# Prompt attention with two heads in turn on TensorE, softmax waits by half heads, and one block in four normalised on GpSimd

### Which function is being tuned?

```
def window_attention(q, k, v, q_pos, k_pos, sinks):     # prompt: n = 4 blocks, each sees itself and the block before
    s = jnp.einsum('bnqkgd,bnskd->bnkgqs', qg, k) * (HEAD_DIM ** -0.5)
    diff = q_pos[:, :, None] - k_pos[:, None, :]
    valid = (diff >= 0) & (diff < WINDOW) & (k_pos[:, None, :] >= 0)
    s = jnp.where(valid, s - slopes * diff, NEG)
    m = jnp.maximum(jnp.max(s, axis=-1, keepdims=True), sink)
    p = jnp.exp(s - m)
    p = p / (jnp.sum(p, axis=-1, keepdims=True) + jnp.exp(sink - m))
    return jnp.einsum('bnkgqs,bnskd->bnqkgd', p, v)
...
x = x + 0.5 * swiglu(rms_norm(x, g1)); q = rms_norm(x, g) @ w_q; x = x + window_attention(q, k, v, ...) @ w_o
x = x + 0.5 * swiglu(rms_norm(x, g2))
```

### What does the change do?

TensorE's scores come in steps: the last two blocks of a head and the first two of the next, alternating; the values of two heads alternate product by product, once for every two heads. Waits between TensorE, VectorE and ScalarE count half heads. The queries are scaled by the negative factor, the bias and the sinks are negated, VectorE takes a minimum in place of a maximum, and the separate multiplication by -1 is gone. VectorE normalises the first three blocks of a head and GpSimd the fourth. VectorE now does, per turn, the second half's minima of head h, the first half's of head h + 1, and then the normalising of head h itself.

```diff
@@ -817,30 +820,46 @@
                 job(j + 1, 3, KD, hid_tile, w=1)
 
             def attention():
-                def scores(h):
-
+                def block_scores(h, b):
                     m, p, g = h // 2, 64 * (h % 2), h // 8
                     b0 = 4 if h % 2 == 0 else 0
-                    if h >= 2:
-                        pe.wait_ge(exp_made, h - 1)
-                    elif h == 0:
+                    lo, hi = max(b - 1, 0) * P, (b + 1) * P
+                    c = (b % 2) * 256 + (0 if b else P)
+                    return nc.tensor.matmul(ps[:, b0 + b // 2, c:c + hi - lo], q_p[p:p + 64, m, b * P:(b + 1) * P],
+                                            kdup[p:p + 64, g, lo:hi], start=True, stop=True)
+
+                def scores(h):
+
+                    if h == 0:
                         pe.wait_ge(std_made, 5)
                         pe.wait_ge(k_dup_made, 1)
-
-                    pe.wait_ge(dve_evac, evac(base["q"] + (m if h != 1 else KD - 2)))
+                    pe.wait_ge(dve_evac, evac(base["q"] + (0 if h == 0 else KD - 2)))
                     for b in range(NBLK):
-                        q = q_p[p:p + 64, m, b * P:(b + 1) * P]
-                        lo, hi = (b - 1) * P, (b + 1) * P
-                        if b == 0:
-                            lo = 0
-                        c = (b % 2) * 256 + (0 if b else P)
-                        ins = nc.tensor.matmul(ps[:, b0 + b // 2, c:c + hi - lo], q, kdup[p:p + 64, g, lo:hi],
-                                               start=True, stop=True)
+                        ins = block_scores(h, b)
                     ins.then_inc(scores_done, 1)
 
+                def scores_first(h):
+                    pe.wait_ge(exp_made, 2 * h - 3)
+                    pe.wait_ge(dve_evac, evac(base["q"] + h // 2))
+                    for b in range(2):
+                        ins = block_scores(h, b)
+                    ins.then_inc(scores_done, 1)
+
+                def scores_step(h):
+
+                    pe.wait_ge(exp_made, 2 * h - 1 if h + 1 < N_HEADS else 2 * h - 2)
+                    if h + 1 < N_HEADS:
+                        pe.wait_ge(dve_evac, evac(base["q"] + (h + 1) // 2))
+                    for b in range(2):
+                        ins = block_scores(h, 2 + b)
+                        if h + 1 < N_HEADS:
+                            ins = block_scores(h + 1, b)
+                    ins.then_inc(scores_done, 1)
+
                 def turn(h):
 
                     pe.wait_ge(prob_ready, h + 1)
+                    pe.wait_ge(last_block_ready, h + 1)
                     if h >= 1:
                         pe.wait_ge(pt_ready, h)
                     for t in range(7):
@@ -848,21 +867,22 @@
                                                   prob[h % 2][:, (t + 1) * P:(t + 2) * P], ident[:, :])
                     ins.then_inc(prob_turned, 1)
 
-                def values(h):
-
-                    m, p, g = h // 2, 64 * (h % 2), h // 8
-                    pe.wait_ge(pt_ready, h + 1)
-                    if h == 0:
+                def values(m):
+
+                    pe.wait_ge(pt_ready, 2 * m + 2)
+                    if m == 0:
                         pe.wait_ge(dve_evac, evac(base["q"] + KD - 1))
-                    if h % 2 == 0 and m >= 2:
+                    if m >= 2:
                         pe.wait_ge(att_ready, m - 1)
+                    g = m // 4
                     for b in range(NBLK):
                         for t in ([0] if b == 0 else [2 * b - 1, 2 * b]):
                             kb = b if t == 2 * b else b - 1
-                            ins = nc.tensor.matmul(ps[p:p + 64, 2 + m % 2, b * P:(b + 1) * P],
-                                                   v_tok[:, kb, 64 * g:64 * g + 64],
-                                                   pt[h % 2][:, t * P:(t + 1) * P],
-                                                   start=t in (0, 2 * b - 1), stop=t == 2 * b)
+                            for a in range(2):
+                                ins = nc.tensor.matmul(ps[64 * a:64 * a + 64, 2 + m % 2, b * P:(b + 1) * P],
+                                                       v_tok[:, kb, 64 * g:64 * g + 64],
+                                                       pt[a][:, t * P:(t + 1) * P],
+                                                       start=t in (0, 2 * b - 1), stop=t == 2 * b)
                     ins.then_inc(pv_done, 1)
 
...
@@ -877,15 +897,16 @@
                     if m == 6:
                         pe.wait_ge(v_tok_made, 1)
                         turn(0)
+                scores_first(2)
                 for h in range(N_HEADS + 1):
                     if h + 2 < N_HEADS:
-                        scores(h + 2)
+                        scores_step(h + 2)
+                    if h == N_HEADS:
+                        sample_scores(0)
+                    if h >= 2 and h % 2 == 0:
+                        values(h // 2 - 1)
                     if 0 < h < N_HEADS:
                         turn(h)
-                    if h == N_HEADS - 1:
-                        sample_scores(0)
-                    if h >= 1:
-                        values(h - 1)
 
 
 
...
@@ -1306,14 +1327,18 @@
                 for m in range(KD - 1):
                     prep_next(base["q"] + m)
                     if m == 4:
-                        exponentials(0)
+                        exponentials(0, 0)
+                        exponentials(0, 1)
+                exponentials(1, 0)
                 for h in range(1, N_HEADS + 1):
                     if h < N_HEADS:
-                        exponentials(h)
+                        exponentials(h, 1)
+                    if h + 1 < N_HEADS:
+                        exponentials(h + 1, 0)
                     q = h - 1
                     act.wait_ge(prob_turned, q + 1)
                     if q >= 2:
-                        act.wait_ge(pv_done, q - 1)
+                        act.wait_ge(pv_done, q // 2)
                     nc.scalar.activation(pt[q % 2][:, 0:512], ps[:, 6, :], ACT.Copy)
                     nc.scalar.activation(pt[q % 2][:, 512:7 * P], ps[:, 7, 0:3 * P], ACT.Copy).then_inc(pt_ready, 1)
                     if h == 1:
@@ -1330,19 +1355,20 @@
                     for h2 in range(2):
                         nc.scalar.activation(sample_place(act_hi, g, h2), sample_part(g, h2),
                                              ACT.Copy).then_inc(o_hi_made, 1)
-            def exponentials(h):
+            def exponentials(h, half):
 
                 b0 = 4 if h % 2 == 0 else 0
                 o = 4 * (h % 2)
                 two_banks = ps[:, b0:b0 + 2, :].rearrange("p a n -> p (a n)")
-                act.wait_ge(max_made, h + 1)
-                nc.scalar.activation(sink_exp[:, o:o + 4], neg_max[:, o:o + 4], ACT.Exp, bias=sinks[:, h:h + 1])
-                if h >= 2:
+                act.wait_ge(max_made, 2 * h + half + 1)
+                if half == 0 and h >= 2:
                     act.wait_ge(prob_turned, h - 1)
-                for b in range(NBLK):
+                if half == 1:
+                    nc.scalar.activation(sink_exp[:, o:o + 4], neg_max[:, o:o + 4], ACT.Exp, bias=sinks[:, h:h + 1])
+                for b in (2 * half, 2 * half + 1):
                     t = slice(256 * b + (0 if b else P), 256 * (b + 1))
                     ins = nc.scalar.activation(prob[h % 2][:, t], two_banks[:, t], ACT.Exp,
-                                               bias=neg_max[:, o + b:o + b + 1],
+                                               bias=neg_max[:, o + b:o + b + 1], scale=-1.0,
                                                accum_out=row_sum[:, o + b:o + b + 1])
                 ins.then_inc(exp_made, 1)
             def sample_exponentials(s):
...
@@ -1916,17 +1944,22 @@
                     if m < KD - 1:
                         prep_next(j)
                     if m == 4:
-                        maximum(0)
+                        maximum(0, 0)
+                        maximum(0, 1)
                     if m == 5:
                         normalise(0)
                     if m == 6:
-                        maximum(1)
+                        maximum(1, 0)
+                        maximum(1, 1)
+                maximum(2, 0)
                 normalise(1)
                 for h in range(2, N_HEADS + 1):
                     if h < N_HEADS:
-                        maximum(h)
-                    if h > 2:
-                        normalise(h - 1)
+                        maximum(h, 1)
+                    if h + 1 < N_HEADS:
+                        maximum(h + 1, 0)
+                    if h < N_HEADS:
+                        normalise(h)
                     if h == 5:
                         prep_next(j0 + KD - 1)
                     if h >= 4 and h % 2 == 0:
@@ -1942,26 +1975,25 @@
                         ins = nc.vector.tensor_tensor(sample_place(act_lo, g, h2), sample_part(g, h2),
```

(54 more changed lines are left out.)

### Where does the old version spend its time?

The page is one execution under the profiler, slowest core; times in us unless marked ns, Lnnn a source line. Parts: engine busy times, 40 slices in busy tenths (PEclk is TensorE's granted clock), DMA queues, the critical chain, the costliest instruction groups (busy, mean ns, idle before and its releaser), DMA issues.

```text
span 1979.2 us, 35186 instructions
## 1 busy us (share of the span) xinstructions
PE 1948.4 (98%) x14489; PEld 1925.6 (97%) x14489; DVE 1404.6 (71%) x2063; ACT 962.2 (49%) x1507; POOL 135.1 (7%) x167
## 2 busy tenths in 40 slices
PE   6999999999999999999999999999999999999998
PEld 6999999999999999999999999999988999999997
DVE  7768568578878677478786784785476786774874
ACT  7535335337756345245564452453265663552542
POOL 0000000002200000000010000000010000000000
PEclk9999999999999999999999999999999999999999
DMA  5546345322235355354333553553200353543541
GB/s 174 156 123 181 97 143 157 106 75 81 80 110 149 98 164 160 104 161 147 107 112 106 176 144 102 151 164 106 85 23 1 96 166 112 160 139 107 166 122 59
DMA packets 80207, 241.12 MB, mean 122 GB/s; under 512 B 9104, under 2 KB 15536, under 8 KB 80032
## 3 DMA queue, kind: packets, MB, share of 16 engines
q1 hardware_dynamic: 65152, 188.31, 27.2%
q0 software_dynamic: 13312, 48.66, 12.8%
q10 hardware_dynamic: 1584, 1.90, 0.3%
HBM read 190.52 MB, written 3.69 MB: 98 GB/s over the span
## 4 chain that ended last, share of the span: by engine, by line
PE 93%; DVE 4%; ACT 2%; issue 1%; DMA 0%; DVEq 0%; ACTq 0%
PE ps L603 49%; PE ps L576 39%; PE ps L837 1%; PE ps L862 1%; PE ps L944 1%; PE ps L847 1%; DVE gw_f L1777 0%; PE ps L702 0%; DVE w_lo L1442 0%; DMA x<-xT 0%; ACT xs_hi L1162 0%; DVE gw L1442 0%; DVE xs_lo L1442 0%; ACT w_hi L998 0%; PE ps L710 0%
## 5 line engine op out<-in xcount | busy, mean ns | idle before, releaser
L603 PE MATMUL ps<-xs_hi,gw 128*128 128x288 f32 x4928 | 993.4, 295 | 16.6 <-DVE gw L1442 15.1
L603 PEld LDWEIGHTS ps<-xs_hi,gw 128*128 128x128 f32 x4928 | 793.7, 188 | 19.1 <-DVE gw L1442 16.7
L603 PE MATMUL ps<-xs_lo,gw 128*128 128x288 f32 x2464 | 727.4, 295 | 0.0
L1442 DVE TENSOR_TENSOR gw<-raw,gw 128x1024 fp32r<-128x1024 f32 (+1 forms) x352 | 382.1, 1091 | 121.0 <-ACT gw L1009 65.0
L603 PEld LDWEIGHTS ps<-xs_lo,gw 128*128 128x128 f32 x2464 | 463.0, 188 | 0.3
L576 PE MATMUL ps<-act_hi,w_hi 128*128 128x288 f32 x1648 | 352.5, 296 | 0.7 <-DVE w_lo L1442 0.7
L576 PE MATMUL ps<-act_lo,w_hi 128*128 128x288 f32 x1648 | 352.7, 296 | 0.0
L576 PE MATMUL ps<-act_hi,w_lo 128*128 128x288 f32 x1648 | 352.5, 295 | 0.0
L998 ACT ACTIVATE w_hi<-raw 128x1024 fp32r<-128x1024 f32 (+1 forms) x140 | 141.2, 1008 | 379.5 <-PE ps L576 375.8
L576 PEld LDWEIGHTS ps<-act_hi,w_hi 128*128 128x128 f32 x1648 | 265.3, 189 | 0.9 <-issue 0.9
L576 PEld LDWEIGHTS ps<-act_lo,w_hi 128*128 128x128 f32 x1648 | 265.4, 189 | 0.0
(11 more groups left out here) (211 smaller groups left out, 2043.7 us busy)
## 6 DMA issues: line engine op xcount, KB each, us to landing
raw<-w_gu SPq DMA_DIRECT2D x176, 512.0 KB, 4.2
raw<-raw POOLq DMA_DIRECT2D x87, 512.0 KB, 4.5
raw<-w_gu SPq DMA_DIRECT2D x87, 256.0 KB, 4.5
raw<-w_dn SPq DMA_DIRECT2D x32, 512.0 KB, 3.7
raw<-w_dn SPq DMA_DIRECT2D x32, 384.0 KB, 3.2
raw<-w_dn SPq DMA_DIRECT2D x32, 320.0 KB, 3.0
raw<-w_rec SPq DMA_DIRECT2D x20, 512.0 KB, 3.3
raw<-w_dn SPq DMA_DIRECT2D x32, 192.0 KB, 3.1
```

The source lines that it names most:

```text
L603: ins = nc.tensor.matmul(ps[:, bank, 0:HT], gv(wt, w)[:, 0, p * P:(p + 1) * P], xb(xt, p, b)[:, 0, :], start=start and i == n == 0, stop=s ...
L1442: nc.vector.tensor_tensor(out, a, b, ALU.subtract).then_inc(made, 1)
```

### How long did it take before?

| | us |
|---|---|
| median of 3 runs (1982.09 to 1982.46) | 1982.27 |
| the profiled execution, its span | 1981.29, 1979.2 |
| TensorE busy over the span | 1948.4 (98%) |
| VectorE, ScalarE, GpSimd busy over the span | 1404.6, 962.2, 135.1 |
| 8 us of the attention loop, from 1468 to 1476 us: TensorE, VectorE, ScalarE, GpSimd busy | 8.00, 6.58, 5.84, 1.87 |
| small operations of one head, mean of one: sink exponential, read-out of a row sum, sum, reciprocal | 0.295, 0.206, 0.159, 0.178 |

### Did it help?

The edit hardly moved the run time (+0.18%).

The changed kernel takes 1985.39 us (median of 20 runs, 1982.80 to 1992.91) against 1982.37 us before (20 runs, 1980.95 to 1985.33): ratio 1.0018, 95% interval 1.0012 to 1.0025. It is slower, by 3.0 us; 5.4 us faster was forecast. The runs also spread over 10.1 us, where those of before spread over 4.4. The mean granted clock of TensorE goes with the time, though not strictly: 0.996 in three runs of 1983.60 to 1984.87 us, 0.992 in three of 1988.02 to 1988.68 us, 0.990 in the slowest, 1992.91 us; but the fastest run has 0.995, and one of 1990.73 us has 0.994. The profiled execution is the fastest of them, 1982.80 us, with a span of 1981.0 us, so it shows the loss at its smallest.

The account below looks back on a forecast made before the run. A loop between VectorE and ScalarE was to end last, about 4.0 us a head against 4.30: 4 us over 14 heads, about 1 us more at the end, together about 5.2 us, to 1977.0 us; 8 in 10 between 1970.5 and 1981.5.

Parts of the forecast that it names:

- TensorE stops being the limit: Attention: scores and values of two heads in turn shrink towards half, so TensorE needs about 3 us a head.
- its sum: Whole kernel: 4 us from the loop and about 1 us at the end, together about 5.2 us gained, to 1977.0 us.
- the chain maxima, exponentials, normalising: Attention loop between VectorE and ScalarE: ends last after the change, about 4.0 us a head against 4.30.
- The three multiplies: Normalising on VectorE, per head: three multiplies take 1.0 us of the loop.
- The sink and two exponentials with their read-outs: ScalarE's part of the loop, per head: 1.4 us.
- stay off the path: Normalising: GpSimd's block, 0.97 us for a multiply of the same size, runs beside VectorE's three and adds nothing.
- 0.3 us for each of 14 heads: Attention loop: about 4.0 us a head against 4.30, a gain of 4 us over 14 heads.
- 1 us at the end: End of attention: values of the last two heads overlap as the scores did, worth about 1 us more.
- The way to the other side that the prediction named: Attention loop: GpSimd slows VectorE's multiplies, added hops cost 0.1 us each; 4.5 us a head, about 1985 us.

### Why was the prediction wrong?

**The main cause: TensorE's clock.** The change makes TensorE's work shorter without letting the next work come sooner, so TensorE idles: 4.96 us busy of 8 in the middle of the loop, where it had been busy for all 8. Its granted clock then falls to the lower of its two levels, 1.2 in place of 2.4 GHz, in two stretches of even the fastest run: after an idle 1.45 us at the loop's start, where eight products of scores took 1.84 us in place of 1.13, and after an idle 2.29 us at its end, where products of values started 0.21 us apart in place of 0.11. With otherwise useless transposes in the idle places the clock stayed at full level, the spread of the runs fell from 10.1 to 3.7 us, and the time went from 3.0 us over before to 1.2 us under it (ratio 0.9995, interval 0.9987 to 1.0004, so no measurable gain over before either). So 4.2 us of the 8.4 us between the forecast (5.4 us faster) and the measurement (3.0 us slower) are the clock. The prediction said rightly that TensorE stops being the limit, and treated its idle time as free: its sum has no term for the clock. That is the step that failed. The Trainium skill, "TensorE: Matmul & The Clock Gate", section "What's actually happening", says that the clock is gated by how busy TensorE has been, between 1.2 and 2.4 GHz; the halved pace of the products agrees. Its section "HAM oscillation — how this bites in real kernels" tells of a kernel whose waits for DMA between short bursts of products bring the low clock back in every turn of its loop. Here the waits are for ScalarE, and two of them are followed by the low clock; a wait of 2.43 us in the middle of the loop is not.

**The loop was sized nearly right, in part by luck.** The prediction took the chain maxima, exponentials, normalising as what ends last, 4.0 us a head. That chain is the one that ends last, and it takes 4.06 us in the steady part, with VectorE waiting 11.0 us in all for exponentials. Two errors in its terms cancel. The three multiplies were put at 1.0 us and hold VectorE for 1.14, because GpSimd's multiply beside them slows each multiply of 256 columns from 0.349 to 0.549 us. The sink and two exponentials with their read-outs were put at 1.4 us; the means that the term names add up to 1.60, but the records overlap, and VectorE's next sum starts 1.24 us after the sink's exponential (1472.28 to 1473.52). GpSimd was said to stay off the path; with its block given back to VectorE, two heads took 8.05 us in place of 8.12, so the move bought nothing. The Trainium skill, "SBUF — State Buffer", section "SBUF: two separate sides", says that VectorE, in a mode that uses both its ports, and GpSimd share a pair of ports which the one that starts first holds for a whole instruction while the other is blocked. The slowing agrees. A block for the whole instruction is not seen: GpSimd's multiply lasts from 1473.99 to 1475.00 us, VectorE's three from 1473.93 to 1475.15, and the two of 0.349 us would not fit behind it.

**The gain was counted for too many heads.** The prediction took 0.3 us for each of 14 heads and 1 us at the end. The attention, cut into three stretches, in the three traces (us):

| from, to | before | changed | changed, with the extra transposes |
|---|---|---|---|
| first scores after the query projection, scores of head 8 | 23.96 | 25.40 | 24.53 |
| to the scores of head 14 | 25.80 | 24.36 | 24.38 |
| to the first product of the output projection | 21.22 | 22.22 | 21.45 |
| sum | 70.98 | 71.98 | 70.36 |

The rows that these times are taken from and that are not shown elsewhere, first of before, then of the changed kernel, then of the one with the extra transposes:

```profile
1494.64 1.78 PE L837 MATMUL ps<-keep,gw_f 64*128 64x128 f32 x8
1515.86 0.40 PE L944 MATMUL ps<-act_hi,w_hi 128*128 128x288 f32 x1
...
1494.34 1.13 PE L828 MATMUL ps<-keep,gw_f 64*128 64x256 f32 x8 [1.29 <-ACT gw_f L1370]
1516.56 0.40 PE L965 MATMUL ps<-act_hi,w_hi 128*128 128x288 f32 x1
...
1447.16 1.78 PE L828 MATMUL ps<-keep,gw_f 64*128 64x128 f32 x12
1471.69 1.13 PE L828 MATMUL ps<-keep,gw_f 64*128 64x256 f32 x8 [1.56 <-ACT gw_f L1383]
1496.07 1.13 PE L828 MATMUL ps<-keep,gw_f 64*128 64x256 f32 x8 [0.42 <-ACT gw_f L1383]
1517.52 0.40 PE L978 MATMUL ps<-act_hi,w_hi 128*128 128x288 f32 x1
```

The last two columns differ by 0.87 us at the start and 0.77 us at the end, where the clock had fallen, and by 0.02 us in the middle: in the fastest run, the one traced, the clock costs 1.6 us. The rest of the 4.2 us would be in the slower runs, which have no trace. With the clock up, the start loses 0.6 us against before, the middle gains 1.4 and the end loses 0.2, where the forecast had gains of about 1.8, 1.8 and 1.6 us. In sum that is 0.6 us gained in place of 5.2, and this shortfall is the other half of the miss. The 0.2 us at the end may be the transposes' own cost, as they put the last-but-one pair's values 0.27 us later there. The loss at the start goes with one operation of VectorE: the low part of a weight tile is made there after head 5's normalising (1.21 us at 1465.81 in the changed kernel). Before, VectorE had waits to spare for it and the scores kept their 4.30 us; now it stands on the loop, and the scores after it come 4.47 us after those in front, against 3.33 us in the same place two heads on. These 1.1 us are more than the whole 0.6 us. That this one operation is the reason was read from the trace and not tried by itself.

**The end.** The forecast had the last two heads' values overlap, for 1 us. They do overlap, but what ends last there is the chain of the last heads: transposes wait for ScalarE's copies of the head in front (0.96 and 1.16 us of idle) and the last-but-one pair's values for the copies too (2.29 us). TensorE has no other head's work left to fill those places.

**The way to the other side that the prediction named**, GpSimd's block and added hops between VectorE and ScalarE making the loop take 4.5 us a head, had the time, 1985 us, and not the reason. GpSimd's block does slow VectorE's multiplies, by 0.14 us a head against the forecast, but the loop took 4.06 us, and the clock is not in that account.

What stays open: where the clock falls in the slower runs, which have no trace. The slowest has a mean clock of 0.990, against 0.995 in the profiled one, and is 10.1 us longer. An estimate from these two: 0.005 of 1981 us is 9.9 us of full clock, so the clock could account for nearly all of it. It does not do so in every run: one with 0.994 is 7.9 us longer than the profiled one, and what else slowed it is not known.

### What carries over to other kernels?

When a change takes work off TensorE in a stretch where something else will then end last, look at what its idle time does to the granted clock before counting the gain; a run with idle places filled by products that nobody reads prices the clock, as long as the fillers hold nothing up. A gain per turn of a loop holds for the steady turns only, and the first and last turns, where no other turn's work fills the waits, are to be counted by themselves. A block moved to GpSimd is no gain where VectorE's operations beside it slow down by as much.

### What did the runs show of the hardware that was not expected?

- Waits of 1.45 and 2.29 us at the start and the end of the loop were followed by stretches at half clock, while waits of up to 2.43 us in the middle of the same loop were not. The same wait of 1.45 us at the loop's start was followed by full clock in the kernel that normalises all blocks on VectorE and in the one with products head by head; the first of these lost the clock one step later, after 1.67 us, and the second did not, after the same 1.67 us. With the same program, 20 runs had mean clocks from 0.990 to 0.996. So the length of one wait does not tell whether the clock falls.
- A VectorE multiply of 128x256 float32 by a scalar of each partition took 0.349 us alone and 0.549 us beside a GpSimd multiply of the same kind (1.011 us).
- Products of two heads on the two halves of the array, issued in turn, start 0.11 us apart for each head, as those of one head did alone.
